# Hybrid decoder trunk: four weight slots with splits four units ahead, and norms handed over tile by tile

## The diff under test

The hi and lo weights get four slots each, and every split is of the unit four ahead of the one whose end it waits for; the loops over units are written out where the slot has to be known. Roots and means are made tile by tile. Where the result goes on to the selection of the even mixer (parts 0 and 1), the inverse is still reciprocal times root of the mean; elsewhere it is the reciprocal of the root. The order of both engines between two parts is new, squares and stores of the second output half are moved behind the output's loop into the norm, and four units instead of two run in halves of 256 tokens. The order in which the output's own units are worked off stays.

```diff
+SLOTS = 4
+AHEAD = 4
...
-        w_hi = sb("w_hi", [P, 2, UW], f32r)
-        w_lo = sb("w_lo", [P, 2, UW], f32r)
+        w_hi = sb("w_hi", [P, SLOTS, UW], f32r)
+        w_lo = sb("w_lo", [P, SLOTS, UW], f32r)
...
+        SLOT = [u % SLOTS for u in range(NU)]
+        LAST_USE = [u - SLOTS if u >= SLOTS else None for u in range(NU)]
+        def feeds_selection(i):
+            return any(k == "even" for k, _, _ in parts[i:])
+        def weights(u, at=slice(None)):
+            return w_hi[:, SLOT[u], at], w_lo[:, SLOT[u], at]
...
-        def split_hi(act, v, s):
-            act.wait_ge(w_in[s], (v // 2 + 1) * 16 if isinstance(v, int) else v * 8 + (16 if s == 0 else 8))
-            act.wait_ge(w_free, v + 1)
-            nc.scalar.activation(w_hi[:, s, :], w_raw[:, s, :], ACT.Copy).then_inc(w_hi_ready, 1)
-
-        def split_lo(dve, v, s):
+        def split_hi(act, v):
+            act.wait_ge(w_in[v % 2], (v // 2 + 1) * 16)
+            if LAST_USE[v] is not None:
+                act.wait_ge(w_free, LAST_USE[v] + 3)
+            nc.scalar.activation(weights(v)[0], w_raw[:, v % 2, :], ACT.Copy).then_inc(w_hi_ready, 1)
+        def split_lo(dve, v):
             dve.wait_ge(w_hi_ready, v + 1)
-            nc.vector.tensor_tensor(w_lo[:, s, :], w_raw[:, s, :], w_hi[:, s, :].bitcast(f32), ALU.subtract)\
-                .then_inc(w_ready, 1)
+            wh, wl = weights(v)
+            nc.vector.tensor_tensor(wl, w_raw[:, v % 2, :], wh.bitcast(f32), ALU.subtract).then_inc(w_ready, 1)
...
+            def post_square(i, hf, t):
+                u0, nu = OUT[i]
+                if t < TT - 1:
+                    act.wait_ge(o_full, (TT - 1) * (2 * i + hf) + t + 1)
+                else:
+                    act.wait_ge(w_free, u0 + nu * (hf + 1) + 2)
+                if TT * 2 * i + TT * hf + t > 0:
+                    act.wait_ge(o_sq, TT * (2 * i + hf) + t)
+                at = 24 + 4 * hf + t
+                nc.scalar.activation(tmp[:, 0, :], bank(4 * (1 - hf) + t), ACT.Square,
+                                     scale=(2.0 if parts[i][0] == "ffn" else 1.0) / 32,
+                                     accum_out=stat[:, i + 1, at:at + 1]).then_inc(o_sq, 1)
+            def post(i, t):
+                post_square(i - 1, 1, t)
+                post_mean(i, t)
+            def post_mean(i, t):
+                if feeds_selection(i):
+                    act.wait_ge(full_ssq, TT * (i - 1) + t + 1)
+                    bias = eps[:, 1:2]
+                else:
+                    act.wait_ge(half_ssq, sum(not feeds_selection(k) for k in range(1, i + 1)))
+                    act.wait_ge(o_sq, TT * (2 * i - 1) + t + 1)
+                    bias = stat[:, i, t:t + 1]
+                nc.scalar.activation(stat[:, i, 4 + t:5 + t], stat[:, i, 28 + t:29 + t], ACT.Sqrt,
+                                     bias=bias).then_inc(post_root, 1)
...
+                    act.wait_ge(h_sq, TT * i + t + 1)
+                    nc.scalar.activation(stat[:, i, 16 + t:17 + t], stat[:, i, 12 + t:13 + t], ACT.Sqrt,
+                                         bias=eps[:, 0:1]).then_inc(pre_root, 1)
...
                 if parts[i][0] == "cross":
 
-                    square(0)
-                    square(1)
-                    root(0)
-                    post_root(i, 1)
-                    key(0)
-                    key(1)
-                    square(2)
-                    key(2)
-                    key(3)
-                    square(3)
-                    root(1)
+                    for t in range(TT):
+                        post(i, t)
+                    for k in range(TT):
+                        key(k)
+                        square(k)
                     key(4)
                     upper(0)
                     key(5)
@@ -447,22 +498,32 @@
                     key(7)
                     upper(2)
                     split_units(i, "v", 2)
-                else:
+                elif i == 0:
                     square(0)
                     square(1)
-                    root(0)
-                    if i > 0:
-                        post_root(i, 1)
+                    split_hi(act, 0)
+                    split_hi(act, 1)
                     upper(0)
+                    upper(1)
                     square(2)
+                    square(3)
+                    split_hi(act, 2)
+                    upper(2)
+                    split_hi(act, 3)
+                    upper(3)
+                else:
+                    post(i, 0)
+                    square(0)
+                    post(i, 1)
+                    square(1)
+                    upper(0)
+                    post_square(i - 1, 1, 2)
                     upper(1)
+                    post_mean(i, 2)
+                    post(i, 3)
+                    square(2)
                     square(3)
-                    root(1)
...
                 for hf in range(2):
                     for q in range(nu):
-                        v = u0 + nu * hf + q + 2
-                        if q == nu - 1:
+                        v = u0 + nu * hf + q + AHEAD
+                        if hf == 0 and q == nu - 1:
                             for t in range(TT):
-                                square(hf, t)
-                                if hf == 1 and t == 2:
-                                    post_root(i + 1, 0)
+                                post_square(i, 0, t)
                         if v < NU:
-                            split_hi(act, v, v % 2)
+                            split_hi(act, v)
                         if mem_next and q == 1:
                             mem_upper(i) if hf else mem_norm(i)
-                if i + 1 == NP:
-                    post_root(NP, 1)
...
+            def post(i, t):
+                inv, ms, root = stat[:, i, 8 + t:9 + t], stat[:, i, 28 + t:29 + t], stat[:, i, 4 + t:5 + t]
+                if feeds_selection(i):
+                    dve.wait_ge(o_sq, TT * (2 * i - 1) + t + 1)
+                    nc.vector.tensor_tensor(ms, stat[:, i, 24 + t:25 + t], ms, ALU.add).then_inc(full_ssq, 1)
+                    store_half(i - 1, 1, t)
+                    dve.wait_ge(full_ssq, TT * (i - 1) + t + 1)
+                    link(nc.vector.tensor_scalar(inv, ms, 4 * EPS, None, ALU.add))
+                    link(nc.vector.reciprocal(inv, inv))
+                    dve.wait_ge(post_root, TT * (i - 1) + t + 1)
+                    link(nc.vector.tensor_tensor(inv, inv, root, ALU.mult))
+                else:
+                    store_half(i - 1, 1, t)
+                    dve.wait_ge(post_root, TT * (i - 1) + t + 1)
+                    link(nc.vector.reciprocal(inv, root))
+            def update(i, t):
+                nc.vector.scalar_tensor_tensor(h[:, t, :], f[:, t, :], stat[:, i, 8 + t:9 + t], h[:, t, :],
+                                               ALU.mult, ALU.add).then_inc(h_ready, 1)
...
+                    post(i, 0)
+                    post(i, 1)
+                    post(i, 2)
+                    update(i, 0)
+                    post(i, 3)
+                    update(i, 1)
                     keys(0)
-                    rstd(1)
-                    update(2)
+                    update(i, 2)
+                    scale(0)
                     keys(1)
-                    mean(0)
-                    scale(0)
+                    scale(1)
+                    update(i, 3)
                     keys(2)
-                    scale(1)
+                    scale(2)
                     keys(3)
-                    update(3)
                     keys(4)
                     lower(0)
+                    scale(3)
                     keys(5)
-                    mean(1)
-                    scale(2)
                     keys(6)
                     lower(1)
                     keys(7)
                     lower(2)
                     keys(8)
-                    scale(3)
                     keys(9)
                     return lower
...
+                else:
+                    post(i, 0)
+                    update(i, 0)
+                    scale(0)
+                    post(i, 1)
+                    update(i, 1)
+                    scale(1)
+                    lower(0)
+                    lower(1)
+                    post(i, 2)
+                    update(i, 2)
+                    post(i, 3)
+                    update(i, 3)
+                    scale(2)
+                    scale(3)
+                    lower(2)
+                    lower(3)
+            def last_update():
+                for t in range(TT):
+                    post(NP, t)
+                    update(NP, t)
...
-                    for q in range(nu if hf == 0 else nu - 1):
-                        v = u0 + nu * hf + q + 2
-                        if q == nu - 1:
+                    for q in range(nu):
+                        v = u0 + nu * hf + q + AHEAD
+                        if hf == 0 and q == nu - 1:
```

(217 more changed lines are left out.)

126 lines of the change are left out of this document (46 added, 80 removed).

## What the kernel has to compute

```python
def rmsnorm(x, g):
    return x * lax.rsqrt(jnp.mean(x * x, axis=-1, keepdims=True) + EPS) * g

for layer in range(2):
    f = swiglu(rmsnorm(h, g[FFN1_PRE]), w_gu[layer, 0], w_down[layer, 0])
    h = h + 0.5 * rmsnorm(f, g[FFN1_POST])
    m = mixer(rmsnorm(h, g[MIX_PRE]))            # even_mixer or gla_mixer
    h = h + rmsnorm(m, g[MIX_POST])
    c = mem_cross_attention(rmsnorm(h, g[XA_PRE]), rmsnorm(mem, g[MEM]), w_q, w_kv, w_o)
    h = h + rmsnorm(c, g[XA_POST])
    f = swiglu(rmsnorm(h, g[FFN2_PRE]), w_gu[layer, 1], w_down[layer, 1])
    h = h + 0.5 * rmsnorm(f, g[FFN2_POST])
```

## The kernel as it stood

| what | value |
|---|---|
| median of 3 runs | 2505.68 us (2503.09 to 2506.97) |
| profiled execution | 2504.58 us, its span 2502.8 us |
| TensorE matmul busy | 2350.9 us, 94% of the span |
| VectorE busy | 1042.0 us, 42% |
| ScalarE busy | 824.9 us, 33% |
| mean granted TensorE clock | 0.961 |
| first matmul with weights | 21.27 us from the start |
| one square of a bank (128x512) on ScalarE | 0.60 us, and 0.19 us to read the sum |
| one store of a bank (128x512) on VectorE | 0.69 us |
| `w_hi` of a unit on ScalarE, `w_lo` on VectorE | 1057 ns and 1237 ns on average |

### Its profile

How to read it: one execution, slowest core, us unless ns; L and a number is a source line. 1 busy time by engine, 2 the same in 40 slices (tenths; PEclk the granted TensorE clock), 3 DMA queues, 4 the chain that set the end, 5 groups by cost and what they waited for, 6 DMA issues and landing times. The chain is left out here.

```text
span 2502.8 us, 28783 instructions
## 1 busy us (share of the span) xinstructions
PE 2350.9 (94%) x10520; PEld 1883.6 (75%) x10520; DVE 1042.0 (42%) x1621; ACT 824.9 (33%) x1279; POOL 47.3 (2%) x54
## 2 busy tenths in 40 slices
PE   7999998998899889999989999989989998999998
PEld 6888887573487578888878888877748766888886
DVE  4333225697662453332243332243364444433323
ACT  3232224353253343232233232233434433323321
POOL 0000000230000000000000000000000000000000
PEclk9999998796899999999999999999999999999999
DMA  3222322120133022223222223222203412222232
GB/s 135 95 98 98 104 98 74 42 76 17 51 118 126 34 82 95 100 92 109 93 82 94 100 92 109 93 84 87 84 26 117 142 52 67 84 95 98 93 108 92
DMA packets 61921, 221.55 MB, mean 89 GB/s; under 512 B 7952, under 2 KB 8080, under 8 KB 61856
## 3 DMA queue, kind: packets, MB, share of 16 engines
q1 hardware_dynamic: 57024, 207.64, 24.4%
q10 hardware_dynamic: 4832, 13.03, 1.5%
HBM read 218.55 MB, written 2.10 MB: 88 GB/s over the span
## 5 line engine op out<-in xcount | busy, mean ns | idle before, releaser
L250 DVE TENSOR_TENSOR w_lo<-w_raw,w_hi 128x1024 fp32r<-128x1024 f32 x390 | 482.3, 1237 | 987.9 <-ACT w_hi L246 987.3
L255 PE MATMUL ps<-x_hi,w_hi 128*128 128x512 f32 (+1 forms) x1920 | 736.7, 384 | 24.9 <-DVE x_lo L861 12.6
L256 PE MATMUL ps<-x_lo,w_hi 128*128 128x512 f32 (+1 forms) x1920 | 734.1, 382 | 0.0
L257 PE MATMUL ps<-x_hi,w_lo 128*128 128x512 f32 (+1 forms) x1920 | 734.1, 382 | 0.0
L246 ACT ACTIVATE w_hi<-w_raw 128x1024 fp32r<-128x1024 f32 x390 | 412.2, 1057 | 773.3 <-PE ps L1426 456.8
L255 PEld LDWEIGHTS ps<-x_hi,w_hi 128*128 128x128 f32 x1920 | 367.2, 191 | 100.6 <-DVE x_lo L861 14.4
L257 PEld LDWEIGHTS ps<-x_hi,w_lo 128*128 128x128 f32 x1920 | 366.9, 191 | 68.5
L256 PEld LDWEIGHTS ps<-x_lo,w_hi 128*128 128x128 f32 x1920 | 366.9, 191 | 67.7 <-issue 0.2
L1424 PE MATMUL ps<-w_hi,act_hi 128*128 x704 | 273.9, 389 | 0.0
L1425 PE MATMUL ps<-w_lo,act_hi 128*128 x704 | 273.9, 389 | 0.0
L1426 PE MATMUL ps<-w_hi,act_lo 128*128 x704 | 273.9, 389 | 0.0
(11 more groups left out here) (243 smaller groups left out, 1822.0 us busy)
## 6 DMA issues: line engine op xcount, KB each, us to landing
w_raw<-in_wstream SPq DMA_DIRECT2D x390, 512.0 KB, 3.4
gain_bc<-in_gains ACTq DMA_DIRECT2D x8, 512.0 KB, 4.7
tmp<-in_post_gains ACTq DMA_DIRECT2D x8, 512.0 KB, 4.2
c_mem<-in_mem ACTq DMA_DIRECT2D x2, 1024.0 KB, 4.8
out_dram<-h SPq DMA_DIRECT2D x4, 512.0 KB, 2.6
h<-in_x SPq DMA_DIRECT2D x2, 512.0 KB, 5.9
h<-in_x ACTq DMA_DIRECT2D x2, 512.0 KB, 7.3
c_gain<-in_mem_gains ACTq DMA_DIRECT2D x2, 512.0 KB, 6.0
```

What stands on the lines that cost most here:

```text
L250: nc.vector.tensor_tensor(w_lo[:, s, :], w_raw[:, s, :], w_hi[:, s, :].bitcast(f32), ALU.subtract)\
L255: nc.tensor.matmul(dst, wh, xh, start=start, stop=False)
L256: nc.tensor.matmul(dst, wh, xl, start=False, stop=False)
L257: return nc.tensor.matmul(dst, wl, xh, start=False, stop=stop)
```

## On the chip

Change in run time: +0.55%.

| | before | after |
|---|---|---|
| median, measured together, 7 runs each | 2504.89 us (2498.9 to 2508.15) | 2517.82 us (2514.27 to 2522.09) |
| ratio to before | | 1.0055, 95% interval 1.0042 to 1.0068 |
| span of the profiled execution | 2502.8 us | 2516.0 us |
| TensorE busy | 2350.9 us | 2357.6 us |

The account below looks back on a forecast made before the run. TensorE was taken as busy for 94% of the span, with about 80 of 152 us idle where the change acts. 22 us gained against 28 lost, less some slack, took 2505.7 to 2510 us, range 2497 to 2521.

Parts of the forecast that it names:

- 28 us lost: Sum of booked losses: 14.5 at five boundaries, 2 before the selection, 3.6 for units in halves, 7.8 at two cross-attentions.
- 22 us gained: Sum of booked gains: 18 from weight waits, 3 at the start, 1 from last updates ending earlier.
- about 2 us of slack: Later waits in attention, which four slots were also said to ease, taken off the loss to reach 2510 us.
- the gain of the four slots: TensorE's weight waits: it runs two units further before needing a new one, removing 18 of 19.9 us.
- the split ahead of the squares: Output loop's last pass: the split waits for the last down matmul, and squares, stores and roots of all tiles follow it.
- Its size at a boundary: Two tiles go serially, so the first matmul comes 2.9 us later at five boundaries, 14.5, plus 2 before the selection.
- The gain at the start: Program start: norm tile by tile with half units moves the first weight matmul from 21.3 to about 16 us, worth 3.
- The end of the program: Last updates end 1 us earlier.
- Four units in halves: Behind norms: two more units in halves cost 0.6 us at six places, 3.6 us.
- The gap at the cross-attentions: Each of two cross-attentions waits some 3.9 us for two stores, 7.8 us lost.
- the other side: Boundaries: DVE and ScalarE pipeline two tiles better, first matmul keeps its time, about 2490 us; faster by over 0.2% had 0.3.

## Looking back

### Why the prediction was right in direction and order, and wrong in its gains

The prediction said 2510 us, some 4 us slower than before, from 28 us lost, 22 us gained and about 2 us of slack. Measured were 2517.8 us against 2504.9, so 13 us slower. The main cause of the loss is the order of one split at the end of each output. The step of the prediction that failed is the gain of the four slots.

**The main cause: the split ahead of the squares. Right.** The prediction named the last pass of each output's loop. There the split of the unit four ahead waits for the last matmul of the output, and the change puts it in front of the squares of the second output half on ScalarE and of their stores on VectorE. With that one split moved back behind the first tiles, and the rest of the change kept, the kernel took 2482.3 us: 35 us less than the changed kernel, and 0.85% less than the kernel before. So the order of that one unit turns a gain of about 21 us into a loss of 13. The trace shows the mechanism. Before, the first square of the second half ran at 377.36 us, 4 us ahead of the end of the matmuls; after, at 382.34, behind a `w_hi` that had idled the engine for 4.38 us. ScalarE took its instructions in order, so work that was ready waited behind work that was not. The Trainium skill says so too ("Perfetto Trace Analysis", section on the Tensor Engine instruction: ScalarE and VectorE are strict FIFO), and the trace agrees with it, with those 4.38 us.

**Its size at a boundary. Right, with some luck.** The prediction laid out a chain of two tiles from the durations and had the first weight matmul 2.9 us later at each of five boundaries, and 2 us more than that at the one in front of the selection. From the last matmul to the first weight matmul it took 15.1 instead of 12.3 us at four boundaries, 2.9 later, and 16.1 instead of 12.3 in front of the even mixer, 3.9 later where 4.9 were forecast. But the steps that it listed add up to 4.8 us a tile and end at 392.1 us, not at the 394.1 that it wrote. In the trace the second scaling ends at 394.75, as a tile takes 5.5 us there: the small operations between the large ones, which the list left out, make the difference.

**The clock. Missing.** From one FFN's first weight matmul to the next one's the kernel takes 4.5 us longer, of which 2.9 are the wait at its end. These are the stretch in front of the first of these matmuls, and 15 us behind it, in the kernel before and in the changed one:

```profile
905.77:918.03 12.26, 3.65 (x17) 3.28 (x17) 11.69 (x21) 8.78 (x17) 0.00 (x0) 0.72 0.01 2
918.03:933.03 15.00, 15.00 (x113) 15.00 (x114) 7.67 (x11) 4.70 (x7) 0.00 (x0) 0.89 0.21 70
```

```profile
905.93:921.05 15.12, 3.91 (x17) 3.16 (x17) 9.93 (x14) 8.44 (x20) 0.00 (x0) 0.62 0.13 37
921.05:936.05 15.00, 14.99 (x106) 15.00 (x107) 9.98 (x15) 7.28 (x15) 0.00 (x0) 0.81 0.06 18
```

The number behind the count of POOL is the granted clock: 0.81 instead of 0.89 in the 15 us, and 106 matmuls instead of 113. That is 0.08 x 15 = 1.2 us of full clock. In the first 5 us of it the granted clock was 0.50, the level of 1.2 GHz, against 0.66 before. Over all five boundaries it was 0.81 to 0.88 in the 15 us instead of 0.89 each time, an estimated 3.6 us. The Trainium skill ("TensorE: Matmul & The Clock Gate", Part 1) says that the gate halves the clock of an idle array and that activity releases it; the rows in front of the weight matmuls agree, with 0.62 in the emptier stretch against 0.72.

The length of the gap does not settle what the clock costs behind it. These are the 15 us behind the same boundary, first with the last split moved back (a gap of 9.7 us) and then with four slots and splits four ahead alone (a gap of 12.3 us):

```profile
906.13:921.13 15.00, 15.00 (x110) 15.00 (x111) 11.12 (x16) 8.33 (x16) 0.00 (x0) 0.85 0.20 62
```

```profile
911.24:926.24 15.00, 14.95 (x119) 14.46 (x120) 8.07 (x12) 5.85 (x9) 0.00 (x0) 1.00 0.24 81
```

The shorter gap has a lower clock behind it than the 12.26 us of the kernel before, and a gap of nearly that same length has the full clock. So what sets the share at a boundary stays open.

**The gain at the start. Wrong: 3 us predicted, 0.1 measured.** The first weight matmul came 4.8 us earlier, at 16.4 instead of 21.3 us, but the last matmul of the first FFN ended at 381.28 instead of 381.40. The matmuls behind the early start followed each other every 0.21 us up to 22.1 us and every 0.12 us from then on (two rows of each, changed kernel):

```profile
17.22 0.41 PE L293 MATMUL ps<-x_hi,w_hi 128*128 128x256 f32 x1
17.44 0.41 PE L294 MATMUL ps<-x_lo,w_hi 128*128 128x256 f32 x1
...
22.30 0.28 PE L293 MATMUL ps<-x_hi,w_hi 128*128 128x256 f32 x1
22.41 0.28 PE L294 MATMUL ps<-x_lo,w_hi 128*128 128x256 f32 x1
```

The kernel before has 0.12 us from its third matmul on:

```profile
21.90 0.28 PE L255 MATMUL ps<-x_hi,w_hi 128*128 128x256 f32 x1
22.02 0.28 PE L256 MATMUL ps<-x_lo,w_hi 128*128 128x256 f32 x1
```

The 27 slow ones cost an estimated 27 x 0.09 = 2.5 us, which is most of the 3. The clock as the cause is read from this spacing alone, as the granted clock shows 1.00 in that stretch. The end of the program came 0.4 us earlier, where 1 was forecast. The 2 us of slack for later waits in attention are not in the trace either: TensorE waits 16.9 us for `e_p` before and 17.0 after, and 7.4 us for `c_p` both times.

**The gain of four slots. Wrong: 18 us predicted, 6 measured.** This is the step that failed. The prediction took 18 of the 19.9 us of waits for weight residues as time on the path. With four slots and splits four ahead alone, and the norms of the kernel before, the kernel took 2496.3 us against 2502.4 for the kernel before beside it, 6 us less (ratio 0.9974, 0.9963 to 0.9985). In the even mixer the gain is real, some 7 us. In the first cross-attention it is nothing: TensorE's several waits of 1 to 3 us for residues turn into one of 6.3 us in front of the first query unit, and the stage takes 103.3 us, where it took 103.5. In the second the stage is 3.6 us shorter, and that trace gives about as much back in the query units and the attention behind, where the granted clock was lower (0.93 instead of 1.00 in the attention). Where the waits turn into one, ScalarE's splits wait for loads. The first query unit needs the values, their copy out of PSUM stands behind the last split, and this split waits for its load. With the copy moved one split ahead, the wait fell from 4.1 to 1.4 us and the changed kernel from 2517.8 to 2507.2 us. That the loads bind because `w_raw` still has two buffers is a reading; no run had more of them.

**Four units in halves. Wrong in sign.** The prediction booked 3.6 us as their cost. With two units in halves instead of four the changed kernel took 2527.6 us, 10 us more: waits for `x_lo` in front of weight units grew from 5.4 to 15.1 us, and about 3 us more came from a lower clock in one attention. The halves may cost what was booked, but in this order they save more, as they cover the norm of the third and fourth tile.

**The gap at the cross-attentions. Right as a wait, wrong as a cost.** Two waits for stores, 3.9 us each, were predicted, and two of 3.9 us are in the trace. But the prediction added them to its sum beside the slots' gain in the same stage. From the mixer's first output matmul to the first query unit, gap and gain nearly cancel: +0.1 us in the first of them and -1.1 in the second.

**The sum, and the other side.** That 2510 us came within 8 us of the measured time is in part luck. The gains of 22 us were about 6.5 by the figures above (6, 0.1 and 0.4). With a total of 13 us lost, that leaves about 19.5 us for the losses, where 28 were booked. Both sides were too large, and the errors cancelled in part. For the case that the first matmul keeps its old time, the prediction named 2490 us, but its own terms give 2505.7 - 22 + 3.6 + 7.8 = 2495. With the split behind the first tiles the kernel takes 2482.3 us. That this is near 2490 says little for the sum, as its gain of the slots was wrong. It does show that the handover tile by tile is the better form in that order, with 9.7 us from the last matmul to the first weight matmul against 12.3 with pairs.

### What to carry to other kernels

When work is moved further ahead in a loop, look at its last passes: a prefetch that waits for the engine that is just finishing, put in front of the epilogue on an in-order engine, turns overlapped work into serial work. Put such an item behind whatever is ready first.

A wait that the profile names is worth its length only if nothing else is about to bind. Ask what the waited-for unit itself waits for (here a load, and a copy queued behind a split).

### What the runs showed of the hardware

The first weight matmul came 4.8 us earlier at the beginning of the program, and the first FFN ended 0.1 us earlier: matmuls of 256 columns followed each other every 0.21 us up to 22.1 us, and every 0.12 us behind. The granted clock of the profile shows 1.00 for both.

The same instructions of attention took 43.1 us at a mean granted clock of 1.00 in the changed kernel and 46.0 us at 0.93 with two units in halves, and in the second cross-attention 46.1 us at 0.93 with four slots alone against 43.1 us at 1.00 in the changed kernel. Their code was the same; what set the clock there stays open.

In the 15 us behind a boundary the granted clock was 0.89 after a gap of 12.26 us, 0.81 after 15.12 us, 0.85 after 9.69 us and 1.00 after 12.34 us, in four kernels. The length of the gap alone does not tell it.
